# Encoder trunk: another order of the second output projection's quarters, and the last head's weights turned by VectorE and GpSimd

## The chip, the cores and the metric

The kernel runs on one core of a Trainium2 chip, in one launch. The metric is the device time of that launch in microseconds.

## The reference

The input is one sequence of 256 tokens of 2048 channels in float32. It passes two layers and a last RMSNorm. Each layer is a mixer and an MLP with a squared ReLU, both behind an RMSNorm and both added to the residual. The first mixer is dilated attention in 12 heads beside Fourier mixing. The second, which matters here, is differential attention in 8 heads: each has two softmax maps of 256x256 and values of 256 columns. Cut to what matters:

```python
p = softmax(logits + bias)                 # two maps a head
a = p[:, :, 0] - lam * p[:, :, 1]
o = einsum('bhqk,bkhe->bqhe', a, v)        # v: 256 columns a head
o = rmsnorm(o, subln_g) * (1.0 - lambda_init)
x = x + o.reshape(B, S, 2048) @ w_out      # the second output projection
x = x + square(relu(rmsnorm(x, g) @ w1)) @ w2
```

## The kernel before

**Split numbers.** Every large product is made of three matmuls in a rounded float32 form (fp32r): each operand is a sum of a high and a low part, and the product is high x high + high x low + low x high. ScalarE makes the high part of the weights (`split_hi`, L465, a copy that rounds), VectorE the low part (`split_lo`, L800, a subtraction). The weights stream from HBM in units of 1 MB, one after another in the order of the array `weights`, through a ring `raw` of four slots; the split parts go to rings `w_hi` and `w_lo` of four halves. So ScalarE may make a half's high part only when TensorE has used the half that lies four back (`w_used`), VectorE's low part follows (`hi_ready`), TensorE waits for it (`lo_ready`), and SP's queue loads a new unit when the low part of the unit four back is done.

**The four programs.** Each engine runs a list of units written out by hand, in the same order. `quarter(u, before, first, second)` of ScalarE and of VectorE splits the two halves of the unit two places ahead of TensorE's, and does small steps before them (`before`), between them (`first`) and behind them (`second`). TensorE's `quarter(..., middle, late, after)` does the 24 matmuls of a unit in two halves; each half treats the first 128 tokens and then the other 128, and small steps can stand between the halves (`middle`), between the tokens of the second half (`late`) or behind (`after`). Instructions of an engine run in order, so a step that waits holds all behind it.

**The second output projection** (`wide_stage(U_OUT1, ...)`, TensorE L1338 to L1340) has four column groups of 512 columns; each needs all 16 tiles of `mid`, the heads' outputs in feature-major order, in four quarters of four tiles. A head makes two tiles; the last head (head 7 of this layer, number 19 of both) makes tiles 14 and 15, wanted by a group's fourth quarter. Before, the order is group 0 quarters 0 to 3, then group 1, 2 and 3. The last head is finished while group 0 runs:

- `scores1(1, 7)` on TensorE, the softmax and `combine(7)` on VectorE and ScalarE make its weights `attn`.
- The weights must be turned (tokens against keys). For all other heads `turn_attn` is a VectorE transpose within 32x32 blocks (L1031), GpSimd moves the 16 blocks (`exchange_attn`, L409), and ScalarE (`copy_attn`, L557) and VectorE (`lo_attn`, L962) split the result in two pieces of 256 columns. For the last head alone TensorE turns them with four transposes (L1407) into `ps_attn_t`, and ScalarE (L561) and VectorE (L966) split it in one piece each.
- `attend1(7)` (L1384) multiplies them with the values into `ps_o`; `o_squares(7)` (L736), `head_norm(7)` (L1189, GpSimd's power in `output_inverse` L432, L1197) normalise; TensorE's `turn_output(7)` (L1617) turns the result; `hi_att1(7)` (L747) and `lo_att1(7)` (L1208) write the tiles 14 and 15.

**Behind a finished group** VectorE adds it to the residual (`add_group`, L909, two adds), turns its tokens with `turn_x` in four parts of four transposes (L894), and with ScalarE splits the four turned tiles for the MLP (`turned_hi` L501, `turned_lo` L869); ScalarE squares its tokens for the norm (`squares`, L507).

Of the kernel before, what the change touches and what calls it, by code (L numbers as in the profile page):

```python
# [13 lines left out]
P = 128  # L14
# [36 lines left out]

VECTOR1 = LEAN1


# [75 lines left out]
def trunk(nc, first_x, x_fm, x_tok, opening, weights, final_gain, subln, lambdas, positions, w_fnet,  # L130
          channel_dft, position_dft, identity, out):
    ctx = ExitStack()
    with ctx:
# [6 lines left out]
        def sem(name):  # L140
            return ctx.enter_context(nc.semaphore(name))
# [118 lines left out]
        qk_hi, qk_ready = sem("qk_hi"), sem("qk_ready")  # L260
        pt_ready, pt_copied, pt_split = sem("pt_ready"), sem("pt_copied"), sem("pt_split")
        attn_blocked, attn_turned = sem("attn_blocked"), sem("attn_turned")
# [31 lines left out]
        def columns(g):  # L294

            return slice(g * WIDE, (g + 1) * WIDE)

        def by_vector(n):

            return n < A_HEADS + VECTOR1  # L300

        def vector_turns(n):

            return min(n, A_HEADS + VECTOR1)

        def tensor_turns(n):

            return n - vector_turns(n)

# [76 lines left out]
        def _(pool):  # L386
# [25 lines left out]
            def exchange_attn(n):  # L412

                pool.wait_ge(attn_blocked, vector_turns(n) + 1)
                if n:
                    pool.wait_ge(pt_split, n)
                spread_quadrants(turned_attn, attn_blocks0 if n < A_HEADS else attn_blocks1, attn_turned)
# [8 lines left out]
            def output_inverse(h):  # L426

                pool.wait_ge(omean_ready, h + 1)
                pool.wait_ge(attn_turned, QUADS * QUADS * vector_turns(A_HEADS + h + 1))
                if h:  # L430
                    pool.wait_ge(out_turned, QUADS * QUADS * min(h, VECTOR1))
                pool.tensor_tensor(o_inv, o_mean, minus_half[:], ALU.pow).then_inc(oinv_ready, 1)  # L432
# [6 lines left out]
            for h in range(C_HEADS):  # L439
                if h < VECTOR1:  # L440
                    exchange_attn(A_HEADS + h)
                output_inverse(h)
                if h < VECTOR1:
                    exchange_output(h)
# [10 lines left out]
        def _(act):  # L455
# [95 lines left out]
            def copy_attn(n):  # L551
                def step():
                    act.wait_ge(o_ready, n)
                    if by_vector(n):
                        act.wait_ge(attn_turned, QUADS * QUADS * (vector_turns(n) + 1))
                        for kt in range(QT):
                            ins = act.activation(token_blocks(attn_t[:, 0, kt, :]), turned_rows(turned_attn, kt), ACT.Copy)  # L557
                        ins.then_inc(pt_copied, 1)
                    else:
                        act.wait_ge(pt_ready, tensor_turns(n) + 1)  # L560
                        act.activation(attn_t[:, 0, :, :], ps_attn_t[:, :, ::-1], ACT.Copy).then_inc(pt_copied, 1)  # L561
                return step
# [190 lines left out]
            for h in range(C_HEADS):  # L753
# [9 lines left out]
                if h < LEAN1:  # L763
# [5 lines left out]
            end = C_HEADS - 1  # L769
            wide_stage(U_OUT1, G_OUT1, N_FFN1,  # L770
                       (dict(first=[exps(1, A_HEADS + 2 * end + 1, HEADS - 1)]), dict(first=[copy_attn(HEADS - 1), hi_att1(end - 1)]),
                        dict(before=[o_squares(end)], first=[hi_att1(end)]), none))
            feed_forward(act, 1, up_group, down_group)
# [21 lines left out]
        def _(dve):  # L795
# [161 lines left out]
            def lo_attn(n):  # L957
                def step():
                    dve.wait_ge(pt_copied, n + 1)
                    if by_vector(n):  # L960
                        for kt in range(QT):
                            ins = dve.tensor_tensor(token_blocks(attn_t[:, 1, kt, :]), turned_rows(turned_attn, kt),  # L962
                                                    token_blocks(attn_t[:, 0, kt, :].bitcast(F32)), ALU.subtract)
                        ins.then_inc(pt_split, 1)
                    else:
                        dve.tensor_tensor(attn_t[:, 1, :, :], ps_attn_t[:, :, ::-1], attn_t[:, 0, :, :].bitcast(F32),  # L966
                                          ALU.subtract).then_inc(pt_split, 1)
                return step
# [55 lines left out]
            def turn_attn(n):  # L1024

                def step():
                    k = vector_turns(n)
                    dve.wait_ge(attn_ready, QT * (n + 1))
                    if k:
                        dve.wait_ge(attn_turned, QUADS * QUADS * k)  # L1030
                    dve.transpose(blocks_out(attn_blocks0 if n < A_HEADS else attn_blocks1), blocks_in(attn_of(n))  # L1031
                                  ).then_inc(attn_blocked, 1)
                return step
# [22 lines left out]
            for h in range(A_HEADS):  # L1056
# [12 lines left out]
                if h == BIAS_FIRST:  # L1069
                    dve.wait_ge(bias_rest, 16 * QT)  # L1070
                softmax = [score_rows(0, h, QT * h, h), normalise(h)] + ([turn_attn(h)] if by_vector(h) else [])
                if g >= 0:
# [89 lines left out]
            def combine(h):  # L1162

                def step():
                    n = A_HEADS + 4 * h
                    dve.wait_ge(exp_done, QT * A_HEADS + 4 * (h + 1))
                    dve.wait_ge(attn_ready, QT * (A_HEADS + h))
                    dve.reciprocal(row_inv[:], row_sum[:]).then_inc(soft_steps, 1)
                    dve.wait_ge(soft_steps, n + 1)
                    dve.tensor_scalar(lam_inv[:], row_inv[:, 1, :], neg_lam[:], None, ALU.mult  # L1170
                                      ).then_inc(soft_steps, 1)
                    for t in range(QT):
                        dve.tensor_scalar(part0[:, t, :], probs[:, 0, t, :], row_inv[:, 0, t:t + 1], None, ALU.mult
                                          ).then_inc(soft_steps, 1)
                    dve.wait_ge(soft_steps, n + 4)
                    if h and by_vector(A_HEADS + h - 1):
                        dve.wait_ge(attn_blocked, vector_turns(A_HEADS + h))
                    else:
                        dve.wait_ge(pt_ready, tensor_turns(A_HEADS + h))
                    for t in range(QT):  # L1180
                        dve.scalar_tensor_tensor(attn[:, t, :], probs[:, 1, t, :], lam_inv[:, t:t + 1],
                                                 part0[:, t, :], ALU.mult, ALU.add).then_inc(attn_ready, 1)
                return step
# [46 lines left out]
            for h in range(C_HEADS):  # L1230
# [14 lines left out]
                if h < LEAN1:  # L1245
# [5 lines left out]
            end = C_HEADS - 1  # L1251
            wide_stage(U_OUT1, G_OUT1, N_FFN1, out_banks,
                       (dict(first=[scores1(1, end), combine(end)]), dict(before=[lo_attn(HEADS - 1)], first=[lo_att1(end - 1)]),
                        dict(before=[head_norm(end)], first=[lo_att1(end)])))
            dve.wait_ge(qk_ready, 2 * A_HEADS + 4 * C_HEADS)
# [42 lines left out]
        def _(pe):  # L1298
# [88 lines left out]
            def scores(m, qk, read):  # L1387

                def step():
# [6 lines left out]
                    ins.then_inc(scores_ready, 1)  # L1396
                return step

            def turn_attn(n):

                def step():
                    pe.wait_ge(attn_ready, QT * (n + 1))
                    if n > A_HEADS + VECTOR1:
                        pe.wait_ge(mid_ready, MID_ATT1 + 2 * (n - A_HEADS))
                    for kt in range(QT):
                        for t in range(QT):
                            ins = pe.transpose(ps_attn_t[:, kt, t * P:(t + 1) * P],  # L1407
                                               attn[:, t, kt * P:(kt + 1) * P], ident[:])
                    ins.then_inc(pt_ready, 1)
                return step  # L1410
# [231 lines left out]
            for h in range(C_HEADS):  # L1642
# [9 lines left out]
                if h < LEAN1:  # L1652
# [4 lines left out]
            end = C_HEADS - 1  # L1657
            wide_stage(U_OUT1, G_OUT1, out_banks,
                       ((bank_read(v_split, QT * (3 + C_HEADS // V_HEADS1)), narrow_free(W_FF1 - 1)),
                        (bank_read(scores_read, HEADS + C_HEADS), bank_read(scores_read, HEADS + C_HEADS)),  # L1660
                        both(QT * (G_OUT1 + 1)), both(QT * (G_OUT1 + 2))),
                       MID_ATT1, (dict(middle=[scores1(1, end)]),
                                  dict(late=[turn_attn(HEADS - 1)], after=[attend1(end)]),
                                  dict(after=[turn_output(end)]), none))
            feed_forward(pe, 1, up_group, down_group)
# [46 lines left out]
def weight_units(w_in, w_out0, ff1, ff2, w_qkv, w_out1):  # L1712
# [27 lines left out]
    for h in range(C_HEADS):  # L1740
        units += [t[2 * h], t[n + 2 * h], t[2 * h + 1], t[n + 2 * h + 1]]
        if h < LEAN1:
            group_v, part = values_of(h)
            units += values[group_v][part:part + 2]
    units += groups(w_out1) + mlp(ff1[1], ff2[1])
    return np.ascontiguousarray(opening), np.stack(units)
# [62 lines left out]
```

## Time and profile before

| | us |
|---|---|
| median of 3 runs | 2121.62 |
| lowest and highest run | 2121.31, 2122.38 |
| the profiled execution, its own time | 2121.17 |
| its span in the trace | 2119.4 |
| TensorE busy | 2110.4 |
| VectorE busy | 1561.0 |
| ScalarE busy | 1037.8 |
| GpSimd busy | 226.3 |

The profile is one execution. Its span runs from the first to the last instruction that the trace shows; the time of the run is 1.77 us longer. In the rows below times are microseconds from the start of the span. An idle time in brackets is that of the engine just ahead of the instruction, with what ended it. PE is TensorE, DVE is VectorE, ACT is ScalarE, POOL is GpSimd; L and a number is a line of the kernel before.

### The profile page before, as it was taken

Reading aid. Unit: us, or ns where it says so; the run is one execution under the profiler, and the core shown is the slowest. Engines: PE = TensorE matmul, PEld = TensorE weight load, DVE = VectorE, ACT = ScalarE, POOL = GpSimd, SP = SyncE. Lnnn points to the kernel's source line nnn. Section 1 sums busy time; section 2 is a strip of 40 time slices with the busy share of each in tenths; the row PEclk is TensorE's granted clock in tenths of the full one; section 3 lists DMA queues with packets and bytes.
Section 4 is the critical chain, followed back from the end, with each engine's and each line's share of the span. In section 5 each row is a group of like instructions: output and inputs, shape, how many; then the busy total and the mean of one; then the engine's idle time right before and its main releaser. Section 6 shows DMA issues by size and latency. Waiting matters only on the chain.

```text
span 2119.4 us, 26973 instructions
## 1 busy us (share of the span) xinstructions
PE 2110.4 (100%) x9926; PEld 1767.5 (83%) x9926; DVE 1561.0 (74%) x2264; ACT 1037.8 (49%) x1385; POOL 226.3 (11%) x444
## 2 busy tenths in 40 slices
PE   9999999999999999999999999999999999999998
PEld 8888888888888888888888888888888888888887
DVE  7888788864774685579878888897756856764875
ACT  6544455543543453454545555555435534544543
POOL 1444400000000000000015353100000000000000
PEclk9999999999999999999999999999999999999999
DMA  9644446555555555555544444455555555555453
GB/s 335 237 179 167 171 176 227 193 203 194 198 192 188 190 187 209 185 201 182 197 178 179 178 179 163 177 198 199 198 189 189 183 213 180 199 199 195 183 218 119
DMA packets 63601, 409.36 MB, mean 193 GB/s; under 512 B 6677, under 2 KB 12565, under 8 KB 15482
## 3 DMA queue, kind: packets, MB, share of 16 engines
q1 hardware_dynamic: 60304, 402.42, 51.9%
q10 hardware_dynamic: 2730, 3.55, 0.5%
q8 instruction: 78, 1.28, 0.2%
q0 software_dynamic: 448, 1.77, 0.2%
q14 instruction: 41, 0.34, 0.0%
HBM read 405.58 MB, written 2.14 MB: 192 GB/s over the span
## 4 chain that ended last, share of the span: by engine, by line
PE 99%; issue 0%; DMA 0%; DVE 0%; ACT 0%; POOLq 0%; POOL 0%; DVEq 0%; ACTq 0%
PE acc L1306 11%; PE ps_scores L1338 7%; PE ps_scores L1339 7%; PE ps_scores L1340 7%; PE acc L1339 6%; PE acc L1338 6%; PE acc L1340 6%; PE acc L1310 5%; PE ps_v L1338 4%; PE ps_v L1339 4%; PE ps_v L1340 4%; PE ps_aux L1338 3%; PE ps_aux L1339 3%; PE ps_aux L1340 3%; PE ps_o L1338 3%; PE ps_attn_t L1339 3%
## 5 line engine op out<-in xcount | busy, mean ns | idle before, releaser
L800 DVE TENSOR_TENSOR w_lo<-raw,w_hi 128x1024 fp32r<-128x1024 f32 x744 | 907.0, 1230 | 385.3 <-ACT w_hi L465 379.2
L465 ACT ACTIVATE w_hi<-raw 128x1024 fp32r<-128x1024 f32 x744 | 782.3, 1057 | 719.8 <-PE acc L1340 224.4
L1306 PE MATMUL acc<-gx,w_hi 128*128 128x512 f32 x960 | 302.8, 397 | 0.0
L1117 DVE STREAM_TRANSPOSE logits<-bias 32x256 f32<-32x256 f32 x512 | 223.3, 436 | 75.6 <-ACT bias L695 67.3
L1338 PE MATMUL ps_scores<-w_hi,mid 128*128 128x512 f32 x640 | 249.0, 389 | 0.0
L1339 PE MATMUL ps_scores<-w_lo,mid 128*128 128x512 f32 x640 | 249.0, 389 | 0.0
L1340 PE MATMUL ps_scores<-w_hi,mid 128*128 128x512 f32 x640 | 249.0, 389 | 0.0
L1310 PEld LDWEIGHTS acc<-gx,w_lo 128*128 128x128 f32 x960 | 180.3, 188 | 42.6
L1310 PE MATMUL acc<-gx,w_lo 128*128 128x256 f32 x960 | 188.9, 278 | 0.0
L1306 PEld LDWEIGHTS acc<-gx,w_hi 128*128 128x128 f32 x960 | 147.3, 189 | 1.4 <-issue 0.5
L1340 PEld LDWEIGHTS ps_scores<-w_hi,mid 128*128 128x128 f32 x640 | 120.1, 188 | 25.0
L1338 PEld LDWEIGHTS ps_scores<-w_hi,mid 128*128 128x128 f32 x640 | 120.1, 188 | 24.9
L1339 PEld LDWEIGHTS ps_scores<-w_lo,mid 128*128 128x128 f32 x640 | 120.1, 188 | 24.9
L1339 PE MATMUL ps_aux<-w_lo,gx 128*128 128x512 f32 x320 | 124.7, 390 | 0.0
L1338 PE MATMUL ps_aux<-w_hi,gx 128*128 128x512 f32 x320 | 124.7, 390 | 0.0
L1340 PE MATMUL ps_aux<-w_hi,gx 128*128 128x512 f32 x320 | 124.5, 389 | 0.0
L1338 PE MATMUL acc<-w_hi,mid 128*128 128x512 f32 x312 | 121.7, 390 | 0.0
L1338 PE MATMUL ps_v<-w_hi,mid 128*128 128x512 f32 x312 | 121.6, 390 | 0.0
L1340 PE MATMUL ps_v<-w_hi,mid 128*128 128x512 f32 x312 | 121.4, 389 | 0.0
L1339 PE MATMUL ps_v<-w_lo,mid 128*128 128x512 f32 x312 | 121.4, 389 | 0.0
L1340 PE MATMUL acc<-w_hi,mid 128*128 128x512 f32 x312 | 121.4, 389 | 0.0
L1339 PE MATMUL acc<-w_lo,mid 128*128 128x512 f32 x312 | 121.4, 389 | 0.0
(221 smaller groups left out, 3281.8 us busy)
## 6 DMA issues: line engine op xcount, KB each, us to landing
raw<-weights_dram SPq DMA_DIRECT2D x372, 1024.0 KB, 4.8
raw<-opening_dram SPq DMA_DIRECT2D x5, 512.0 KB, 8.0
bias<-bias_line SPq DMA_DIRECT2D x2, 1024.0 KB, 9.4
x<-x_tok_dram SPq DMA_DIRECT2D x2, 1024.0 KB, 12.0
bias<-bias_line ACTq DMA_DIRECT2D x2, 1024.0 KB, 8.4
raw<-opening_dram SPq DMA_DIRECT2D x5, 256.0 KB, 5.4
bias<-x_fm_dram SPq DMA_DIRECT2D x5, 256.0 KB, 8.1
bias<-bias_line SPq DMA_DIRECT2D x2, 512.0 KB, 13.4
```

What stands on the lines that cost most here:

```text
L465: act.activation(w_hi[:, n % RING, :], raw[:, u % RAW_SLOTS, part * HALF:(part + 1) * HALF], ACT.Copy).then_inc(hi_ready, 1)
L800: dve.tensor_tensor(w_lo[:, n % RING, :], raw[:, u % RAW_SLOTS, part * HALF:(part + 1) * HALF], w_hi[:, n % RING, :].bitcast(F32), ALU.sub ...
L1117: ins = dve.transpose(turned_blocks[j * QUAD:(j + 1) * QUAD, :, :, i, :], hidden_blocks[i * QUAD:(i + 1) * QUAD, :, :, j, :])
L1306: pe.matmul(acc[w % 2][:], w_hi[:, n % RING, j * P:(j + 1) * P], gx[:, kt, :], start=kt == 0, stop=False)
L1310: ins = pe.matmul(acc[w % 2][:, SEQ:], w_lo[:, n % RING, i * P:(i + 1) * P], gx[:, kts[i], 0:SEQ], start=False, stop=kts[i] == KT - 1)
L1338: pe.matmul(banks[t], hi, w_hi[:, n % RING, cols], start=at == 0, stop=False)
L1339: pe.matmul(banks[t], hi, w_lo[:, n % RING, cols], start=False, stop=False)
L1340: ins = pe.matmul(banks[t], lo, w_hi[:, n % RING, cols], start=False, stop=at == KT - 1)
```

## The change

The 16 quarters of the second output projection are taken in another order: quarters 0 to 2 of column group 0, quarters 0 to 2 of group 1, the fourth quarter of group 0, the fourth quarter of group 1, and then groups 2 and 3 as before. The array `weights` is permuted in the same way. The list of small steps of each engine is written out anew for the 16 places (`out1_tasks`): `attend1(7)` stands between the halves of place 4, `turn_output(7)` in the second half of place 5, and the steps of groups 0 and 1 are laid out from place 6 on. TensorE's `turn_attn` is gone, with its semaphore `pt_ready`: the last head's weights take the way of all other heads over VectorE and GpSimd. The functions `by_vector`, `vector_turns` and `tensor_turns`, which told the two ways apart, are gone.

```diff
+OUT1_ORDER = [(g, q) for g in range(2) for q in range(3)] + [(g, 3) for g in range(2)] + \
+             [(g, q) for g in range(2, COL_GROUPS) for q in range(4)]
...
@@ gpsimd
             def exchange_attn(n):
-                pool.wait_ge(attn_blocked, vector_turns(n) + 1)
+                pool.wait_ge(attn_blocked, n + 1)
...
             for h in range(C_HEADS):
-                if h < VECTOR1:
-                    exchange_attn(A_HEADS + h)
+                exchange_attn(A_HEADS + h)
                 output_inverse(h)
...
@@ scalar
             def copy_attn(n):
                 def step():
                     act.wait_ge(o_ready, n)
-                    if by_vector(n):
-                        act.wait_ge(attn_turned, QUADS * QUADS * (vector_turns(n) + 1))
-                        for kt in range(QT):
-                            ins = act.activation(token_blocks(attn_t[:, 0, kt, :]), turned_rows(turned_attn, kt), ACT.Copy)
-                        ins.then_inc(pt_copied, 1)
-                    else:
-                        act.wait_ge(pt_ready, tensor_turns(n) + 1)
-                        act.activation(attn_t[:, 0, :, :], ps_attn_t[:, :, ::-1], ACT.Copy).then_inc(pt_copied, 1)
+                    act.wait_ge(attn_turned, QUADS * QUADS * (n + 1))
+                    for kt in range(QT):
+                        ins = act.activation(token_blocks(attn_t[:, 0, kt, :]), turned_rows(turned_attn, kt), ACT.Copy)
+                    ins.then_inc(pt_copied, 1)
...
-            wide_stage(U_OUT1, G_OUT1, N_FFN1,
-                       (dict(first=[exps(1, A_HEADS + 2 * end + 1, HEADS - 1)]), dict(first=[copy_attn(HEADS - 1), hi_att1(end - 1)]),
-                        dict(before=[o_squares(end)], first=[hi_att1(end)]), none))
+            out1_tasks = {0: dict(first=[exps(1, A_HEADS + 2 * end + 1, HEADS - 1)]), 1: dict(first=[hi_att1(end - 1)]),
+                          3: dict(second=[copy_attn(HEADS - 1)]), 4: dict(first=[o_squares(end)]),
+                          5: dict(first=[hi_att1(end)]),
+                          7: dict(first=[squares(N_FFN1, G_OUT1, 0)]),
+                          8: dict(first=[turned_hi(N_FFN1, 0)], second=[squares(N_FFN1, G_OUT1 + 1, 1)]),
+                          10: dict(first=[turned_hi(N_FFN1, 1)]),
+                          12: dict(first=[squares(N_FFN1, G_OUT1 + 2, 2)]), 13: dict(first=[turned_hi(N_FFN1, 2)])}
+            for i in range(KT):
+                quarter(U_OUT1 + i, **out1_tasks.get(i, none))
...
@@ vector
-            wide_stage(U_OUT1, G_OUT1, N_FFN1, out_banks,
-                       (dict(first=[scores1(1, end), combine(end)]), dict(before=[lo_attn(HEADS - 1)], first=[lo_att1(end - 1)]),
-                        dict(before=[head_norm(end)], first=[lo_att1(end)])))
+            def added(i, g):
+                return add_group(U_OUT1 + i, G_OUT1 + g, g, out_banks)
+
+            def turned_part(g, i):
+                return turn_x(N_FFN1, G_OUT1 + g, g, i)
+
+            out1_tasks = {0: dict(first=[scores1(1, end), combine(end), turn_attn(HEADS - 1)]),
+                          1: dict(first=[lo_att1(end - 1)]), 3: dict(second=[lo_attn(HEADS - 1)]),
+                          4: dict(second=[head_norm(end)]), 5: dict(second=[lo_att1(end)]),
+                          6: dict(first=[added(6, 0), turned_part(0, 0)], second=[turned_part(0, 1)]),
+                          7: dict(first=[added(7, 1), turned_part(0, 2)], second=[turned_part(0, 3)]),
+                          8: dict(first=[turned_lo(N_FFN1, 0), turned_part(1, 0)], second=[turned_part(1, 1)]),
+                          9: dict(first=[turned_part(1, 2)], second=[turned_part(1, 3)]),
+                          10: dict(first=[turned_lo(N_FFN1, 1)]),
+                          11: dict(first=[added(11, 2), turned_part(2, 0)], second=[turned_part(2, 1)]),
+                          12: dict(first=[turned_part(2, 2)], second=[turned_part(2, 3)]),
+                          13: dict(first=[turned_lo(N_FFN1, 2)]),
+                          15: dict(first=[added(15, 3), turned_part(3, 0)], second=[turned_part(3, 1)])}
+            for i in range(KT):
+                quarter(U_OUT1 + i, **out1_tasks.get(i, none))
...
@@ tensor
-                       MID_ATT1, (dict(middle=[scores1(1, end)]),
-                                  dict(late=[turn_attn(HEADS - 1)], after=[attend1(end)]),
-                                  dict(after=[turn_output(end)]), none))
+            out1_tasks = {0: dict(middle=[scores1(1, end)]), 4: dict(middle=[attend1(end)]),
+                          5: dict(late=[turn_output(end)])}
+            for i, (g, q) in enumerate(OUT1_ORDER):
+                quarter(U_OUT1 + i, q, mid, out_banks[g], first_rows_done, free=out1_free[g],
+                        tiles=(mid_ready, MID_ATT1) if g == 0 else None, **out1_tasks.get(i, none))
...
@@ weight_units
-    units += groups(w_out1) + mlp(ff1[1], ff2[1])
+    out1 = groups(w_out1)
+    units += [out1[4 * g + q] for g, q in OUT1_ORDER] + mlp(ff1[1], ff2[1])
```

## Rows read from the trace of the kernel before

**Rows 1.** The page: busy time of the engines, and the granted clock in 40 slices

```profile
PE 2110.4 (100%) x9926; PEld 1767.5 (83%) x9926; DVE 1561.0 (74%) x2264; ACT 1037.8 (49%) x1385; POOL 226.3 (11%) x444
...
PEclk9999999999999999999999999999999999999999
```

**Rows 2.** Timeline of TensorE in the projection: start, us, engine, line, operation, count [idle before]

```profile
1335.21 0.60 PE L1407 MATMUL ps_attn_t<-ident,attn 128*128 128x128 f32 x4
...
1335.88 0.39 PE L1339 MATMUL acc<-w_lo,mid 128*128 128x512 f32 x1
...
1336.80 0.40 PE L1340 MATMUL acc<-w_hi,mid 128*128 128x512 f32 x1
1337.38 1.62 PE L1384 MATMUL ps_o<-v_tok,attn_t 128*128 128x256 f32 x12 [0.18 <-DVE attn_t L966]
...
1350.20 0.39 PE L1338 MATMUL ps_scores<-w_hi,mid 128*128 128x512 f32 x1
```

**Rows 3.** Timeline of VectorE in the projection (columns as above)

```profile
1336.54 0.69 DVE L966 TENSOR_TENSOR attn_t<-ps_attn_t,attn_t 128x512 fp32r<-128x512 f32 x1 [0.29 <-ACT attn_t L561]
...
1340.46 0.17 DVE L1189 TENSOR_SCALAR o_stats<-o_stats 128x2 f32<-128x2 f32 x1
1341.43 0.88 DVE L1197 TENSOR_SCALAR pos_dft<-ps_o,o_stats 128x256 f32<-128x256 f32 x2 [0.81 <-POOL o_stats L432]
...
1345.81 0.88 DVE L1208 SCALAR_TENSOR_TENSOR mid<-ps_attn_t,sub_gain,mid 128x256 fp32r<-128x256 f32 x2 [1.65 <-ACT mid L747]
...
1348.83 1.23 DVE L800 TENSOR_TENSOR w_lo<-raw,w_hi 128x1024 fp32r<-128x1024 f32 x1 [0.85 <-ACT w_hi L465]
1349.97 0.68 DVE L909 TENSOR_TENSOR x<-x,ps_v 128x512 f32<-128x512 f32 x1
1350.57 0.68 DVE L909 TENSOR_TENSOR x<-x,acc 128x512 f32<-128x512 f32 x1
1351.29 1.78 DVE L894 STREAM_TRANSPOSE logits<-x 32x256 f32<-32x256 f32 x4
1353.10 1.23 DVE L800 TENSOR_TENSOR w_lo<-raw,w_hi 128x1024 fp32r<-128x1024 f32 x1
1354.36 1.78 DVE L894 STREAM_TRANSPOSE logits<-x 32x256 f32<-32x256 f32 x4
...
1363.47 1.67 DVE L869 SCALAR_TENSOR_TENSOR gx<-logits,head,gx 128x256 fp32r<-128x256 f32 x4
1365.05 2.35 DVE L800 TENSOR_TENSOR w_lo<-raw,w_hi 128x1024 fp32r<-128x1024 f32 x2
1367.82 1.23 DVE L800 TENSOR_TENSOR w_lo<-raw,w_hi 128x1024 fp32r<-128x1024 f32 x1 [0.42 <-ACT w_hi L465]
1370.59 1.23 DVE L800 TENSOR_TENSOR w_lo<-raw,w_hi 128x1024 fp32r<-128x1024 f32 x1 [1.55 <-ACT w_hi L465]
...
1428.82 1.67 DVE L869 SCALAR_TENSOR_TENSOR gx<-logits,head,gx 128x256 fp32r<-128x256 f32 x4
```

**Rows 4.** GpSimd's copies: timeline rows, and one line's durations in ns (min/median/max)

```profile
1299.82 10.23 POOL L409 COPY turned_attn<-bias 32x128 f32<-32x128 f32 x16
...
1301.05 9.00 POOL L409 COPY turned_attn<-bias 32x128 f32<-32x128 f32 x15
...
1329.03 7.72 POOL L409 COPY bias<-bias 32x128 f32<-32x128 f32 x16 [5.44 <-DVE bias L1219]
...
L409 POOL COPY turned_attn<-bias x112: 283/289/1370, 1082.9 to 1308.9; 32x128 f32<-32x128 f32 x112
```

**Rows 5.** Timeline of ScalarE at the end of the projection's first column group

```profile
1347.74 1.06 ACT L465 ACTIVATE w_hi<-raw 128x1024 fp32r<-128x1024 f32 x1 [1.02 <-PE acc L1340]
1350.40 1.06 ACT L465 ACTIVATE w_hi<-raw 128x1024 fp32r<-128x1024 f32 x1 [1.60 <-PE acc L1340]
```

**Rows 6.** Timeline of VectorE for head 18 of the same layer

```profile
1298.95 0.71 DVE L1031 STREAM_TRANSPOSE bias<-attn 128x512 f32<-128x512 f32 x1
...
1311.31 0.75 DVE L962 TENSOR_TENSOR attn_t<-turned_attn,attn_t 128x256 fp32r<-128x256 f32 x2
```

More of the change, by code:

```diff
@@ L260, in trunk @@
         qk_hi, qk_ready = sem("qk_hi"), sem("qk_ready")
-        pt_ready, pt_copied, pt_split = sem("pt_ready"), sem("pt_copied"), sem("pt_split")
+        pt_copied, pt_split = sem("pt_copied"), sem("pt_split")
         attn_blocked, attn_turned = sem("attn_blocked"), sem("attn_turned")
@@ L296, in columns @@
             return slice(g * WIDE, (g + 1) * WIDE)
[L298 to L308, printed above, removed]
         def attn_of(n):
@@ L428, in output_inverse @@
                 pool.wait_ge(omean_ready, h + 1)
-                pool.wait_ge(attn_turned, QUADS * QUADS * vector_turns(A_HEADS + h + 1))
+                pool.wait_ge(attn_turned, QUADS * QUADS * (A_HEADS + h + 1))
                 if h:
@@ L959, in step @@
                     dve.wait_ge(pt_copied, n + 1)
[L960 to L967, printed above, removed]
+                    for kt in range(QT):
+                        ins = dve.tensor_tensor(token_blocks(attn_t[:, 1, kt, :]), turned_rows(turned_attn, kt),
+                                                token_blocks(attn_t[:, 0, kt, :].bitcast(F32)), ALU.subtract)
+                    ins.then_inc(pt_split, 1)
                 return step
@@ L1026, in step @@
                 def step():
-                    k = vector_turns(n)
                     dve.wait_ge(attn_ready, QT * (n + 1))
-                    if k:
-                        dve.wait_ge(attn_turned, QUADS * QUADS * k)
+                    if n:
+                        dve.wait_ge(attn_turned, QUADS * QUADS * n)
                     dve.transpose(blocks_out(attn_blocks0 if n < A_HEADS else attn_blocks1), blocks_in(attn_of(n))
@@ L1070, in _ @@
                     dve.wait_ge(bias_rest, 16 * QT)
-                softmax = [score_rows(0, h, QT * h, h), normalise(h)] + ([turn_attn(h)] if by_vector(h) else [])
+                softmax = [score_rows(0, h, QT * h, h), normalise(h), turn_attn(h)]
                 if g >= 0:
@@ L1175, in step @@
                     dve.wait_ge(soft_steps, n + 4)
[L1176 to L1179, printed above, removed]
+                    dve.wait_ge(attn_blocked, A_HEADS + h)
                     for t in range(QT):
@@ L1396, in step @@
                     ins.then_inc(scores_ready, 1)
[L1397 to L1409, printed above, removed]
                 return step
@@ L1657, in _ @@
             end = C_HEADS - 1
[L1658 to L1661, printed above, removed]
-                       MID_ATT1, (dict(middle=[scores1(1, end)]),
-                                  dict(late=[turn_attn(HEADS - 1)], after=[attend1(end)]),
-                                  dict(after=[turn_output(end)]), none))
+            out1_free = ((bank_read(v_split, QT * (3 + C_HEADS // V_HEADS1)), narrow_free(W_FF1 - 1)),
+                         (bank_read(scores_read, HEADS + C_HEADS), bank_read(scores_read, HEADS + C_HEADS)),
+                         both(QT * (G_OUT1 + 1)), both(QT * (G_OUT1 + 2)))
+            out1_tasks = {0: dict(middle=[scores1(1, end)]), 4: dict(middle=[attend1(end)]),
[3 more added lines that the diff above has]
+                        tiles=(mid_ready, MID_ATT1) if g == 0 else None, **out1_tasks.get(i, none))
             feed_forward(pe, 1, up_group, down_group)
```

## The prediction

> **What bounds the kernel now.** I read the busy table first, then the granted clock, then the stage by engine. [rows 1] say that TensorE is busy all the time and that its clock stands at the upper of its two levels (2.4 GHz) in every slice; so the time is the sum of TensorE's instructions, and an edit counts only where it removes TensorE work, or makes TensorE wait. The profiled run took 2121.17 us, 1.77 us more than its span of 2119.4 us; the median of the runs is 2121.62 us, 0.45 us above it. I make the sum on the profiled run and add that 0.45 at the end. 0.2% (4.24 us) is about what a measurement of this kernel can tell from no change.
>
> In the timeline of TensorE [rows 2] the reader is to see the four transposes of the last head, and the only gap of the stage ahead of `attend1`. I call the 16 quarters of the projection slots 0 to 15, and T(i) the moment at which the first matmul after slot i could start. A slot is 24 matmuls, two halves of 12. The adds of two neighbouring column groups start at 1349.97 and, 1.14 us behind the `w_lo` of 1370.59, at 1371.73 [rows 3]: four slots take 21.76 us, a slot 5.44, a half 2.72, a matmul 0.227. VectorE [rows 3] must make one `w_lo` a half (1.23 us), and the work of the finished group lies between them. Its idle time in a group is 0.42 + 1.55 = 1.97 us of 21.76: all the slack there is.
>
> **What is removed.** The four transposes: the first starts at 1335.21, and the second matmul behind them at 1335.88, where 1335.21 + 0.227 = 1335.44 would do: 0.44 us [rows 2]. The gap ahead of `attend1` goes too: 1337.38 against 1336.80 + 0.227 = 1337.03, 0.35 us. Nothing else of TensorE goes: upper bound of the gain 0.79 us, 0.04%. ScalarE's and VectorE's single copies of 512 columns become two of 256, priced below. On the Trainium skill: the page "VectorE: DVE Perf Modes", section "Rules for kernel authors", advises TensorE for a 128x128 transpose whose result may stand in PSUM, which speaks against this change; the rows agree that TensorE's path is the short one (0.44 us against the 10.23 us of GpSimd's copies in [rows 4]), and by it the change has nothing to win beyond the bound just given.
>
> **What is added on VectorE and GpSimd.** T(3) comes earlier than 1350.20, the start of group 1 now [rows 2], by the 0.35 us gap, `attend1` (12 matmuls of half the columns, about 1.4 us) and two sets of transposes (0.88): 1347.5. `turn_attn(19)` is one transpose of 0.71 us [rows 6] on weights that were ready by 1335.21 [rows 2]; the `w_lo` behind it ends by 1337.2, and slot 2's second half needs it at T(3) - 8.16 = 1339.3. Cost 0, under 2.1 us of cover. GpSimd then copies 16 blocks, behind `exchange_output(6)`, which ends at 1336.75; the like copies took 10.23 us [rows 4], so 1347.0. ScalarE asks for them behind its `w_hi`, at T(3) + 0.20 + 1.06 = 1348.8, so they are hidden by 1.8 us; behind them on GpSimd is only `output_inverse(7)`, due at 1357.6 by (b) below. SP's queue and the loads keep their order (only the contents of `weights` are permuted); a load waits for the `w_lo` of four units earlier, and even with VectorE 2 us late it is issued some 10 us ahead of its use.
>
> **Three new waits at the slots' seams.** In all three ScalarE and VectorE do the small step `second`, that is behind the split of the slot's second half, and that split waits until TensorE has finished the slot. The common start of the chain: ScalarE's `w_hi` starts 0.20 after T (1350.40 against 1350.20), takes 1.06, VectorE follows 0.03 later (1347.74 + 1.06, 1348.83), and the instruction behind `w_lo` starts 1.14 after it (1349.97) [rows 2, 3, 5]: T + 2.43. A result on VectorE frees TensorE 0.15 later (1336.54 + 0.69 to 1337.38) [rows 2, 3].
> (a) `attend1(7)` stands between the halves of slot 4, at T(3) + 2.72. `lo_attn(19)` is behind the split of slot 3: 2.43 + 0.75 (two pieces, [rows 6]) + 0.15 = T(3) + 3.33. ScalarE's two pieces run under `w_lo`. Wait 0.61 us.
> (b) `turn_output(7)` stands in slot 5 behind 18 matmuls, at T(4) + 4.08. `head_norm(7)` is behind the split of slot 4: 2.43, then from the mean to the end of the norm 1.85 (1340.46 to 1341.43 + 0.88 [rows 3], with GpSimd's power between), and 0.15: T(4) + 4.43. Wait 0.35 us.
> (c) Slot 6's second half wants the last head's two tiles at T(5) + 2.72. `lo_att1(7)` is behind the split of slot 5: 2.43 + 0.88 (1345.81 [rows 3]) + 0.15 = T(5) + 3.46. Wait 0.74 us.
> Together 1.70 us. Each could be 0 only if the split did not wait for TensorE, and no row of the stage shows that; so I take them whole.
>
> **The bunched column groups.** Groups 0 and 1 now end one slot apart (T(6), T(7)), and VectorE turns both before slot 11. Counting from T(6): the second add waits for the slot's end, so the first turn starts at 0.20 + 0.72 (1350.57 to 1351.29) = 0.92. The pitches [rows 3]: a turn of four 1.81, a `w_lo` with a turn behind it 1.26, any other `w_lo` 1.14, both adds and the way to the turn 1.32, `turned_lo` 1.58, and 1.71 where a turn is behind it (1.67 of its own and 0.04). Up to the end of the `w_lo` for slot 15's first half there are 12 turns (21.72), 8 splits of the first kind (10.08), 5 of the second (5.70), 2 pairs of adds (2.64), `turned_lo` 1.71 + 1.58, and the last split itself 1.23: 44.66. With 0.92 and 0.15 that is T(6) + 45.73. TensorE comes to slot 15 at T(6) + 8 x 5.44 = 43.52. So it is made 2.2 us late in all. It comes in pieces: by the same count slot 11 is some 0.5 late, slot 12 some 1.1, slots 14 and 15 the rest. After slot 15 it is over: VectorE is then some 0.7 us further behind than now, and group 3's last tiles, now made at 1428.82 + 1.67 [rows 3], 15 us after T(15), are wanted first at T(15) + 16.3. From there the feed-forward stage has its own pauses. The lower bound of this term is 0 (if splits and turns overlapped fully with what TensorE has in its ring), the upper 2.2 + 3 x 0.42 = 3.5 us (R3). I take 2.2, since all its pitches are from rows of the same work.
>
> **The sum.** -0.79 + 1.70 + 2.2 = +3.1 us on 2121.17, and against the median 2121.62 + 3.1 = 2124.7 us, 0.15% more, within what can be told from no change.
>
> **The rivals.**
> R1, only the gain: the waits do not show and it is 2121.62 - 0.79 = 2120.8. For it: TensorE waits almost nowhere now. Against: each wait is a chain of rows.
> R2, the seams but not the bunching: 2121.62 + 0.91 = 2122.5. For it: two units of weights are split ahead. Against: 44.66 us of VectorE work in 43.5 us of TensorE work.
> R3, slower by over 0.2%, by ScalarE: its `turned_hi` waits for the last turn of a group and stands ahead of a `w_hi`, and VectorE already sits idle for a `w_hi`, 0.42 us once a group (at 1367.82 in [rows 3]). Should that stay in each of three groups though VectorE has no slack, the sum is 3.1 + 1.3 = +4.4, 2126.0. It decides from 1.14 us in all. Against: by the order the `w_hi` is ready some 0.1 us before VectorE asks.
> R4, slower by over 0.2%, by GpSimd: its copy takes 283 ns at best and 1370 ns at worst, and from 1299.82 to 1301.05 one copy went by in 1.23 us, the length of a `w_lo` [rows 4]. If that held for all 16, the exchange would take 16 x 1.23 = 19.7 us, end at 1356.5, and ScalarE, which wanted it at 1348.8, would pass 7.7 us on to `attend1`: 2121.62 + 3.1 + 7.7 = 2132.4. It decides from an exchange of 11.9 + 1.1 = 13 us. Against: VectorE works some 7.3 of the 12 us from 1336.8 (five splits, and about 1.2 for `lo_att1(6)`), and the rest alone holds 16 copies of 289 ns. The Trainium skill ("SBUF — State Buffer", section "SBUF: two separate sides") says that VectorE instructions with two SBUF inputs and GpSimd take a shared pair of ports by an exclusive lock, each for a whole instruction; the trace agrees with it in the 1370 ns copy, and R4 is what the rule would do at its worst.
>
> **Chances.** Forecast 0.68, R1 0.05, R2 0.12, R3 0.10, R4 0.05. The forecast, R1 and R2 lie within 0.2% but for a little, so: faster 0.01, same 0.84, slower 0.15. The range leaves out R1 and R4 and takes in R2 and R3 with some noise of the runs: 2121.3 to 2126.5 us. The likeliest value is 2124.7.
>
> **What would show it.** In the profile after: no TensorE transposes at L1407; a gap of 0.6 us ahead of the `attend1` matmuls, 0.35 ahead of `turn_output`, 0.7 ahead of slot 6's second half, each released by VectorE; no gap until slot 11; then gaps of 0.3 to 0.4 us at the halves of slots 11, 12, 14 and 15, released by `w_lo`, about 2.2 in sum; VectorE without idle time from T(6) to slot 15; GpSimd's 16 copies ending before 1348.8. Wrong it would be if GpSimd's copies ended later than that, if gaps showed in the feed-forward stage behind, or if TensorE's granted clock left its upper level.

## The result and the profile after

The changed kernel takes 2124.81 us (median of 22 runs, 2124.51 to 2125.6), the kernel before, run beside it, 2121.6 us (22 runs, 2121.26 to 2122.38). The ratio is 1.0015, with a 95% interval of 1.0009 to 1.0021: 3.2 us slower, less than the 0.2% taken as the bound of "no change", though the interval leaves out 1. The forecast was 2124.7 us.

The page of the changed kernel, span and busy time of the engines:

```profile
span 2123.0 us, 26986 instructions
...
PE 2112.7 (100%) x9922; PEld 1767.3 (83%) x9922; DVE 1561.7 (74%) x2266; ACT 1037.4 (49%) x1386; POOL 234.8 (11%) x460
...
PEclk9999999999999999999999999999999999999999
```

Against [rows 1], TensorE has four instructions less, and the clock is as it was; GpSimd has the 16 copies more. So the 3.2 us are waits. They are to be found in the timeline of TensorE. Two matmuls follow each other at 0.227 us where nothing is waited for.

```profile
1350.31 0.39 PE L1343 MATMUL ps_scores<-w_hi,mid 128*128 128x512 f32 x1
1351.15 1.66 PE L1387 MATMUL ps_o<-v_tok,attn_t 128*128 128x256 f32 x12 [0.45 <-DVE attn_t L954]
1352.64 0.40 PE L1341 MATMUL ps_scores<-w_hi,mid 128*128 128x512 f32 x1
...
1359.24 0.39 PE L1343 MATMUL ps_scores<-w_hi,mid 128*128 128x512 f32 x1
1359.72 0.66 PE L1607 MATMUL ps_attn_t<-ident,pos_dft 128*128 128x128 f32 x4
1360.13 0.47 PE L1341 MATMUL ps_scores<-w_hi,mid 128*128 128x512 f32 x1
...
1364.10 0.39 PE L1343 MATMUL acc<-w_hi,mid 128*128 128x512 f32 x1
1364.96 0.50 PE L1341 MATMUL ps_v<-w_hi,mid 128*128 128x512 f32 x1 [0.47 <-DVE mid L1193]
1365.30 0.39 PE L1342 MATMUL ps_v<-w_lo,mid 128*128 128x512 f32 x1
...
1367.82 0.39 PE L1341 MATMUL ps_scores<-w_hi,mid 128*128 128x512 f32 x1
...
1386.63 0.39 PE L1343 MATMUL acc<-w_hi,mid 128*128 128x512 f32 x1
1386.98 0.50 PE L1341 MATMUL ps_v<-w_hi,mid 128*128 128x512 f32 x1
1387.31 0.39 PE L1342 MATMUL ps_v<-w_lo,mid 128*128 128x512 f32 x1
...
1389.61 0.39 PE L1343 MATMUL acc<-w_hi,mid 128*128 128x512 f32 x1
1390.05 0.51 PE L1341 MATMUL ps_v<-w_hi,mid 128*128 128x512 f32 x1
1390.39 0.40 PE L1342 MATMUL ps_v<-w_lo,mid 128*128 128x512 f32 x1
...
1413.10 0.39 PE L1343 MATMUL ps_scores<-w_hi,mid 128*128 128x512 f32 x1
1413.55 0.50 PE L1341 MATMUL ps_scores<-w_hi,mid 128*128 128x512 f32 x1
```

The reader is to see, first, 0.84 us where 0.227 would do ahead of `attend1` (0.61 too much), 0.48 ahead of `turn_output` (0.25) and 0.86 ahead of slot 6's second half (0.63). Second, what comes behind a wait is late as well: from the first matmul of 512 columns behind it to the second it is 0.34 us, not 0.227 (1364.96 to 1365.30). With that the three waits cost 0.68, 0.31 and 0.74: 1.73 us. It does not need a wait: behind the last head's four transposes in the kernel before, where nothing was waited for, it is 0.31 (1335.57 to 1335.88). Third, the groups of rows from 1386.63 on: the same small pattern, a wait of 0.1 to 0.2 and 0.11 behind it, stands at the start of seven halves (a and b are the first and second half of a slot), 10b (1386.98), 11a (1390.05), 11b, 12a, 14a, 14b and 15a (1413.55); by the same reading they cost 0.23, 0.33, 0.29, 0.34, 0.29, 0.33 and 0.33, in sum 2.14 us. The list of waits that the profile gives names none of the seven, nor the one ahead of `turn_output`, since the modelled end of the matmul before covers the gap: such waits must be read from the starts.

VectorE over the same stretch:

```profile
1350.25 0.75 DVE L954 TENSOR_TENSOR attn_t<-turned_attn,attn_t 128x256 fp32r<-128x256 f32 x2
...
1358.79 0.88 DVE L1182 TENSOR_SCALAR pos_dft<-ps_o,o_stats 128x256 f32<-128x256 f32 x2 [0.80 <-POOL o_stats L424]
...
1364.04 0.87 DVE L1193 SCALAR_TENSOR_TENSOR mid<-ps_attn_t,sub_gain,mid 128x256 fp32r<-128x256 f32 x2
...
1368.74 1.78 DVE L887 STREAM_TRANSPOSE logits<-x 32x256 f32<-32x256 f32 x4
...
1388.77 1.23 DVE L793 TENSOR_TENSOR w_lo<-raw,w_hi 128x1024 fp32r<-128x1024 f32 x1
...
1412.27 1.22 DVE L793 TENSOR_TENSOR w_lo<-raw,w_hi 128x1024 fp32r<-128x1024 f32 x1
```

Each wait of TensorE has its row: 1350.25 + 0.75 to 1351.15, 1358.79 + 0.88 to 1359.72, 1364.04 + 0.87 to 1364.96. From VectorE's end to TensorE's start it is 0.15 us ahead of `attend1`, but 0.05 at the other two. The `w_lo` of 1388.77 ends at 1390.00, 0.05 us ahead of the matmul at 1390.05, and that of 1412.27 at 1413.49, 0.06 us ahead of slot 15's first matmul. From 1368.74 to there VectorE has no idle time marked, where [rows 3] have 0.42 and 1.55 us a group. GpSimd:

```profile
1329.40 6.84 POOL L401 COPY bias<-bias 32x128 f32<-32x128 f32 x16 [5.44 <-DVE bias L1204]
1336.29 10.15 POOL L401 COPY turned_attn<-bias 32x128 f32<-32x128 f32 x16
```

The last head's copies take 10.15 us, as their like do in [rows 4], and end at 1346.44; ScalarE takes them up at 1348.98.

### The profile page after: what moved, and what is told of

It reads as the page before. It is cut to its first block, busy times and chain, and to the rows that moved or that the text cites. A ratio compares the mean times of both kernels' runs of the same rounds, so it can differ in the third digit from the quotient of the medians.

```text
span 2123.0 us, 26986 instructions
## 1 busy us (share of the span) xinstructions
PE 2112.7 (100%) x9922; PEld 1767.3 (83%) x9922; DVE 1561.7 (74%) x2266; ACT 1037.4 (49%) x1386; POOL 234.8 (11%) x460
## 3 DMA queue, kind: packets, MB, share of 16 engines
HBM read 405.58 MB, written 2.14 MB: 192 GB/s over the span
## 4 chain that ended last, share of the span: by engine, by line
PE 97%; DVE 2%; issue 1%; ACT 0%; DMA 0%; POOL 0%; POOLq 0%; DVEq 0%
PE acc L1309 11%; PE ps_scores L1341 7%; PE ps_scores L1343 7%; PE ps_scores L1342 7%; PE acc L1341 6%; PE acc L1343 6%; PE acc L1342 6%; PE acc L1313 5%; PE ps_v L1341 4%; PE ps_v L1343 4%; PE ps_v L1342 4%; PE ps_aux L1341 3%; PE ps_aux L1342 3%; PE ps_aux L1343 3%; PE ps_o L1343 3%; PE ps_attn_t L1341 3%
```

## The experiments

Each was timed beside the kernel before. Its median was 2121.58 us beside the runs of the first four experiments, 2121.69 beside "The groups further apart" and "`attend1` later in the kernel before", and 2121.73 beside "More copies" and the last two. The profile of the kernel before reaches the stage (`scores1` of the last head) at 1328.37 - 0.71 us, those of the others 0.1 to 1.2 us later; that spread is made in stages that no edit touches, so I compare gaps inside the stage, and medians outside it.

**The order alone.** The kernel before, with the new order and layout of the groups' steps; the last head keeps its transposes on TensorE.

```diff
-            wide_stage(U_OUT1, ...)
+            for i, (g, q) in enumerate(OUT1_ORDER):
+                quarter(U_OUT1 + i, q, ...)
+            # TensorE: 1: late=[turn_attn], after=[attend1]; 2: after=[turn_output]
+            # ScalarE, VectorE: last head in slots 1 and 2 as before, groups from slot 6 as in the changed kernel
```

> The kernel before with the new order of quarters and the changed kernel's layout of the groups' steps from slot 6 on; the last head keeps its transposes on TensorE and its steps in slots 0 to 2. My theory (bunching): VectorE owes the work of groups 0 and 1 at once, whatever way the last head takes, so TensorE waits 2.2 us for w_lo around slots 10 to 15 and the time is 2121.6 + 2.2 = 2123.8 us. Rival (the loss is in the last head's own chain): no w_lo waits, 2121.6 us, same as before.

Measured 2124.14 us (11 runs), ratio 1.0012 (1.0003 to 1.0021). In TensorE's timeline:

```profile
1385.77 0.39 PE L1366 MATMUL acc<-w_hi,mid 128*128 128x512 f32 x1
1386.28 0.50 PE L1364 MATMUL ps_v<-w_hi,mid 128*128 128x512 f32 x1
1386.62 0.40 PE L1365 MATMUL ps_v<-w_lo,mid 128*128 128x512 f32 x1
```

That is half 10b, 0.40 us late with what follows it. The same seven halves as in the changed kernel wait, 2.2 us in sum, and slots 3 to 9 show no gap. So the bunching costs its 2.2 us without the long way of the last head. The median is 2.56 us above that of before. Most of the 0.3 us beyond the gaps lies in the matmuls that follow: without a wait a half starts 2.720 us after the one before it, and the halves with a wait behind or ahead of them (10a to 12a, 13b to 15a) are 2.51 us longer in sum, that is 0.28 us over the seven waits with the 0.11 behind each.

**Fewer turns.** The changed kernel with 12 of group 1's 16 transposes left out, so that the MLP's input is not right in these columns.

```diff
-                    for j in range(QUADS):
+                    for j in range(1 if n == N_FFN1 and g == 1 else QUADS):
                         ins = dve.transpose(turned_blocks[...], x_blocks[...])
```

> The changed kernel with only one of the four transposes in each part of group 1's turn: 12 VectorE transposes, some 5.4 us, are left out, so the MLP's input is wrong in those columns. Theory (VectorE's work is the bound from slot 10 on): all w_lo waits go, 2124.8 - 2.2 = 2122.6 us, and the three waits at the seams stay. Rival (the waits come from ScalarE's turned_hi ahead of a w_hi, or from the loads): they stay, 2124.8 us, or shrink by less than 1 us.

Measured 2122.44 us (10 runs): 2.4 us less than the changed kernel. The waits of slots 4, 5 and 6 are there to 0.01 us (1.7 us in sum), and none behind them. VectorE has idle time again:

```profile
1385.99 1.22 DVE L793 TENSOR_TENSOR w_lo<-raw,w_hi 128x1024 fp32r<-128x1024 f32 x1 [0.16 <-ACT w_hi L456]
...
1393.60 1.23 DVE L793 TENSOR_TENSOR w_lo<-raw,w_hi 128x1024 fp32r<-128x1024 f32 x1 [0.22 <-ACT w_hi L456]
```

ScalarE's order and the loads were the same, so by themselves they do not make the seven waits; VectorE's amount of work does. ScalarE's `turned_hi`, which waits for a group's last turn, also comes sooner in this kernel; that it did not hold VectorE in the changed kernel is shown by VectorE's rows there, which have no idle time.

**The seams.** The changed kernel with the last head's small steps ahead of the split that waits for TensorE.

```diff
# ScalarE, then VectorE, then TensorE
-                          3: dict(second=[copy_attn(HEADS - 1)])
+                          3: dict(first=[copy_attn(HEADS - 1)])
-                          3: dict(second=[lo_attn(HEADS - 1)]), 4: dict(second=[head_norm(end)]), 5: dict(second=[lo_att1(end)]),
+                          3: dict(first=[lo_attn(HEADS - 1)]), 4: dict(first=[head_norm(end)]), 5: dict(first=[lo_att1(end)]),
-                          5: dict(late=[turn_output(end)])
+                          5: dict(middle=[turn_output(end)])
```

> The changed kernel with copy_attn/lo_attn (slot 3), head_norm (slot 4) and lo_att1 (slot 5) moved ahead of the split of the slot's second half, and turn_output between the halves of slot 5. Theory (seams): the three waits of 1.7 us in all came from standing behind a split that waits for TensorE, and vanish: 2124.8 - 1.7 = 2123.1 us, with the w_lo waits of about 2.2 us left. Rival (the waits come from GpSimd's copies, or from the length of the last head's chain itself): they move but stay, 2124.8 us.

Measured 2123.29 us (11 runs), ratio 1.0008 (0.9999 to 1.0017), 1.5 us less than the changed kernel. TensorE in slots 4 and 5:

```profile
1350.34 0.39 PE L1343 MATMUL ps_scores<-w_hi,mid 128*128 128x512 f32 x1
1350.56 1.58 PE L1387 MATMUL ps_o<-v_tok,attn_t 128*128 128x256 f32 x12
...
1357.21 0.39 PE L1343 MATMUL ps_scores<-w_hi,mid 128*128 128x512 f32 x1
1357.44 0.60 PE L1607 MATMUL ps_attn_t<-ident,pos_dft 128*128 128x128 f32 x4
```

0.22 and 0.23 us: no waits, and none ahead of slot 6's second half. The seven waits of VectorE's are all there (2.2 us). The three waits came from the place of the steps, not from the length of the last head's chain (`turn_output` was moved as well, six matmuls sooner).

**The way alone.** The changed kernel with the old order; `attend1` and `turn_output` as late as that order lets them.

```diff
+OUT1_ORDER = [(g, q) for g in range(COL_GROUPS) for q in range(4)]
# TensorE; ScalarE's and VectorE's steps of the last head stand between the splits of slot 3
-            4: dict(middle=[attend1(end)]), 5: dict(late=[turn_output(end)])
+            3: dict(middle=[attend1(end), turn_output(end)])
```

> The changed kernel with the old order of quarters: the last head goes over VectorE and GpSimd, and attend1 and turn_output stand between the halves of slot 3, the last place for them. Theory (the long way needs the new order): TensorE comes to attend1 at about 1344.7, GpSimd's copies end at about 1347, and the rest of the chain (two copies, norm, turn, tiles) has nothing beside it, so TensorE waits some 9.1 us; less the 0.79 us gained it is 2121.6 + 8.3 = 2129.9 us. No waits for w_lo behind it. Rival (the way is hidden in the old order too): 2120.8 us.

Measured 2133.04 us (4 runs), ratio 1.0052 (1.0037 to 1.0067). That is 3.1 us more than I expected. The first rows are TensorE's timeline, the last is one of a table by stretch, in which the first number behind the engines' busy times is the granted clock, as a share of full:

```profile
1345.50 0.39 PE L1337 MATMUL acc<-w_hi,mid 128*128 128x512 f32 x1
1349.11 2.90 PE L1381 MATMUL ps_o<-v_tok,attn_t 128*128 128x256 f32 x12 [3.23 <-DVE attn_t L951]
1354.82 0.66 PE L1601 MATMUL ps_attn_t<-ident,pos_dft 128*128 128x128 f32 x4 [2.81 <-DVE pos_dft L1179]
1357.32 0.79 PE L1335 MATMUL ps_v<-w_hi,mid 128*128 128x512 f32 x1 [1.84 <-DVE mid L1190]
1357.91 0.63 PE L1336 MATMUL ps_v<-w_lo,mid 128*128 128x512 f32 x1
1358.34 0.63 PE L1337 MATMUL ps_v<-w_hi,mid 128*128 128x512 f32 x1
...
1349.10:1362.20 13.10, 8.44 (x28) 6.86 (x29) 2.60 (x6) 1.68 (x6) 0.69 (x1) 0.63 0.06 25
```

From 1345.50 to 1357.32 are 11.8 us, of which a matmul, `attend1` and the transposes need 2.1 at the full clock; 9.7 us are left where 9.1 were expected. They hold more than waits: the clock falls to its lower level (1.2 GHz) during the first wait (granted 1.00 from 1345.9 to 1348.5, 0.50 from 1348.6 to 1351.9), so `attend1` takes 2.90 us where it takes 1.58 to 1.66 in the other kernels, some 1.3 us more. The waits proper are about 8.4 us, 0.7 less than expected. The clock comes back from 1352.1 to 1355.3 and is at 0.50 again until 1362.2, a mean of 0.63 in this stretch; the matmuls behind the last wait follow each other at 0.43 us instead of 0.227, some 2.4 us for the 12 of them. So the long way needs the new order, as the theory says, and the mechanism that I missed is the clock, which costs about 3.7 us.

**More copies.** The changed kernel with 8 more copies on GpSimd.

```diff
+                if n == HEADS - 1:
+                    for i in range(2):
+                        for j in range(QUADS):
+                            pool.tensor_copy(attn_blocks0[...], attn_blocks1[...])
                 spread_quadrants(turned_attn, ...)
```

> The changed kernel with 8 more copies of the same size on GpSimd ahead of the last head's 16 (into a tile that nothing reads any more). In the changed kernel the 16 end at 1346.44 and ScalarE wants them at 1348.98, so 2.5 us are covered. Theory: free copies take 0.34 us, and two w_lo of VectorE (1346.45 and 1349.11) each hold one for 1.2 us, so the copies end at about 1351.2, 2.2 us late: 2124.8 + 2.2 = 2127.0 us. Rival (nothing covers them, 0.64 us each as the 16 took): 2124.8 + 5.1 = 2129.9 us. Rival (the cover is longer): 2124.8 us.

Measured 2127.67 us (8 runs, 2126.5 to 2128.24), 2.9 us more than the changed kernel. The profiled run is the fastest of them, 2126.5 us. GpSimd, and TensorE at `attend1`:

```profile
1336.51 6.17 POOL L412 COPY attn<-bias 32x128 f32<-32x128 f32 x8
1342.73 8.32 POOL L401 COPY turned_attn<-bias 32x128 f32<-32x128 f32 x16
...
1350.52 0.39 PE L1348 MATMUL ps_scores<-w_hi,mid 128*128 128x512 f32 x1
1352.81 1.62 PE L1392 MATMUL ps_o<-v_tok,attn_t 128*128 128x256 f32 x12 [1.90 <-DVE attn_t L959]
```

The copies end at 1351.05 (1351.2 expected), 4.4 us later than in the changed kernel if both are counted from `scores1`, and move `attend1` by 1.45 us only: there is a cover of 3.0 us. I had read 2.5; ScalarE starts its two pieces 1.9 us late, and 0.4 of it is slack between them and `attend1`. The same 16 copies take 8.32 us here and 10.15 in the changed kernel. Beside the former VectorE spends 3.7 us on instructions with two SBUF inputs (three `w_lo`), beside the latter some 7.3 us (five `w_lo` and `lo_att1`). The Trainium skill ("SBUF — State Buffer", section "SBUF: two separate sides") describes a pair of ports that GpSimd and VectorE's instructions with two SBUF inputs lock against each other for a whole instruction; the trace agrees, with copies of 283 to 1370 ns [rows 4]. Two runs, the profiled one and one of 2126.84 us, have a mean granted clock of 1.000 and 0.999; the other six 0.998, and they take 2127.51 to 2128.24. That fits a lower clock behind the wait of 2.1 us, at a price of about 1.1 us, in most of the runs; no trace of such a run was taken, so where its clock was lower is not shown.

**The groups further apart.** The changed kernel with the order (0,0) (0,1) (0,2) (1,0) (1,1) (0,3) (1,2) (1,3), the rest as it was; `attend1` between the halves of slot 4, `turn_output` behind slot 4, and the last head's small steps ahead of the second split.

```diff
+OUT1_ORDER = [(0, 0), (0, 1), (0, 2), (1, 0), (1, 1), (0, 3), (1, 2), (1, 3)] + ...
# VectorE, from slot 5 on
+  5: first=[added(5, 0), turned_part(0, 0)], second=[turned_part(0, 1)]
+  6: first=[turned_part(0, 2)], second=[turned_part(0, 3)]
+  7: first=[turned_lo(N_FFN1, 0), added(7, 1)], second=[turned_part(1, 0)]
+  8: first=[turned_part(1, 1)], second=[turned_part(1, 2)]
+  9: first=[turned_part(1, 3)], second=[turned_lo(N_FFN1, 1)]
```

> The changed kernel with the order group 0 quarters 0 to 2, group 1 quarters 0 and 1, group 0 quarter 3, group 1 quarters 2 and 3: the two groups end two slots apart more (slots 5 and 7) instead of one. attend1 between the halves of slot 4, turn_output behind slot 4, the last head's small steps ahead of the second split. Theory: starting group 0's work 5.4 us earlier is more than the 2.2 us that VectorE lacks, so no w_lo waits; one wait of 0.4 us ahead of turn_output; 2121.6 - 0.79 + 0.4 = 2121.2 us, faster than both kernels but by less than 0.1%. Rival (any order that leaves the four quarters in a row makes VectorE late, because the groups' work before slot 16 is what counts): w_lo waits of 1 us or more, 2122.5 us or above.

Measured 2121.11 us (11 runs), ratio 0.9998 (0.9988 to 1.0007). No wait for a `w_lo` is left, where the rival had 2122.5 us or more; the one wait of the stage is the one foreseen, 0.23 us ahead of `turn_output` and 0.06 behind.

**`attend1` later in the kernel before.**

```diff
-  1: dict(late=[turn_attn(HEADS - 1)], after=[attend1(end)]), 2: dict(after=[turn_output(end)])
+  1: dict(late=[turn_attn(HEADS - 1)]), 2: dict(middle=[attend1(end)], after=[turn_output(end)])
# ScalarE and VectorE, slot 2: o_squares and head_norm from before= to first=
```

> The kernel before with attend1(7) moved from behind slot 1 to between the halves of slot 2, and o_squares and head_norm of that head behind the first split of slot 2. Theory: the 0.35 us gap ahead of attend1 goes and none takes its place, as the norm ends some 0.6 us before turn_output behind slot 2: 2121.6 - 0.35 = 2121.25 us. Rival: the norm is now late for turn_output and the gap only moves, 2121.6 us or a little more.

Measured 2121.77 us (11 runs), ratio 1.0000 (0.9991 to 1.0009): no gain. TensorE:

```profile
1340.94 1.58 PE L1384 MATMUL ps_o<-v_tok,attn_t 128*128 128x256 f32 x12
...
1344.88 0.39 PE L1340 MATMUL acc<-w_hi,mid 128*128 128x512 f32 x1
1345.34 0.66 PE L1617 MATMUL ps_attn_t<-ident,pos_dft 128*128 128x128 f32 x4
1345.76 0.48 PE L1338 MATMUL ps_v<-w_hi,mid 128*128 128x512 f32 x1
```

The gap ahead of `attend1` is gone and stands ahead of `turn_output` (0.23 us and 0.06 behind it). So the rival was right. From the start of `attend1` to the transposes the chain takes 4.40 us, and between them lie 1.42 us of `attend1` and 2.72 of a half: 4.14. I had put the norm's end too early.

**`attend1` between the tokens of a half.** With that number, a hook in TensorE's `quarter` puts `attend1` six matmuls earlier, 1.36 us, so that 5.5 us lie between; in the order with the groups further apart, and in the kernel before.

```diff
-            def quarter(..., middle=(), late=(), after=(), order=range(KT)):
+            def quarter(..., middle=(), late=(), after=(), order=range(KT), early=()):
-                              late if part else (), done ...
+                              late if part else early, done ...
# groups further apart: 4: early=[attend1]; o_squares and head_norm of slot 4 from first= to before=
# kernel before: 2: early=[attend1], after=[turn_output]
```

> The staggered order again, with attend1(7) between the tokens of slot 4's first half (a hook that TensorE's quarter did not have), o_squares and head_norm of the last head ahead of slot 4's splits, and turn_output behind slot 4. In the run before it the norm's chain took 4.40 us from attend1's start to the transposes, and 4.14 us of matmuls lay between. Theory: with 1.36 us more between them the wait of 0.3 us goes and no other comes: 2121.1 - 0.3 = 2120.8 us. Rival (ScalarE's later split or the copies make attend1 itself wait at its earlier place): the wait moves to attend1, 2121.1 us or more.

> The kernel before with attend1(7) between the tokens of slot 2's first half, all else as before. Theory: 0.35 us ahead of attend1 goes, and the norm (4.4 us from attend1's start, with 5.5 us of TensorE's work between) is in time for turn_output behind slot 2: 2121.6 - 0.35 = 2121.3 us. Rival (each place has its own wait, as when it stood between the halves): 2121.6 us or more.

Measured 2120.58 us with the new order (11 runs, ratio 0.9995, 0.9986 to 1.0004) and 2121.18 us in the kernel before (11 runs, ratio 0.9998, 0.9989 to 1.0007). TensorE in the former:

```profile
1348.67 0.39 PE L1341 MATMUL ps_scores<-w_hi,mid 128*128 128x512 f32 x1
1348.89 1.58 PE L1385 MATMUL ps_o<-v_tok,attn_t 128*128 128x256 f32 x12
...
1354.19 0.39 PE L1341 MATMUL ps_scores<-w_hi,mid 128*128 128x512 f32 x1
1354.42 0.60 PE L1605 MATMUL ps_attn_t<-ident,pos_dft 128*128 128x128 f32 x4
```

No wait is left in the stage of either. The former has the lowest median of all: 1.15 us under the kernel before, by its runs (2120.26 to 2121.38 against 2121.24 to 2122.33), with an interval that still takes in 1. The transposes and the wait of before, with what stood behind the wait, explain 0.84 us of it; the rest is not placed.

**All kernels by the length of the stage.** In every trace the time from the first matmul of the MLP behind the projection to the last matmul is the same, 696.09 us. So what an edit does can be read from the start of `scores1` to that first matmul (1327.66 to 1415.48 in the kernel before), in one execution of each:

| | the stage, us | against before | medians, against before |
|---|---|---|---|
| before | 87.82 | | |
| changed | 91.09 | +3.27 | +3.21 |
| the order alone | 90.43 | +2.61 | +2.56 |
| fewer turns | 88.76 | +0.94 | +0.86 |
| the seams | 89.52 | +1.70 | +1.71 |
| the way alone | 99.11 | +11.29 | +11.46 |
| more copies (its fastest run) | 92.54 | +4.72 | +5.94 |
| groups further apart | 87.27 | -0.55 | -0.58 |
| `attend1` later, before | 87.78 | -0.04 | +0.08 |
| between the tokens, further apart | 86.98 | -0.84 | -1.15 |
| between the tokens, before | 87.50 | -0.32 | -0.55 |

## Why the prediction was right

**The gain, -0.79 us.** Right: both parts are gone from the timeline, and the two kernels without waits differ by 0.52 us in the stage (0.6 by the medians, 2120.58 and 2121.18) where the transposes alone are 0.44. With what stood behind the gap the gain is 0.84 us.

**The three seams, +1.70 us.** Measured 1.73: 0.68, 0.31 and 0.74 against 0.61, 0.35 and 0.74. Moving the steps ahead of the split took 1.5 us off. The mechanism is right, but that the sum agrees to 0.03 us is luck, since two errors cancel. The chain to the end of VectorE's step (T + 2.43, then the step) held at each; the 0.15 us from there to TensorE, read ahead of `attend1`, is 0.05 ahead of `turn_output` and of the tiles, so the gaps themselves are 1.49 us. And 0.06 to 0.11 us of each stand behind the wait, which I did not know.

**The bunching, +2.2 us.** Measured 2.14 in the changed kernel, and 2.2 with the order alone. The count itself can be checked: from T(6), the matmul at 1367.82, to slot 15's first at 1413.55 are 45.73 us, the figure that the prediction adds up. One detail was wrong: the first late half is 10b, at slot 10, where I had slot 11. The prediction's own pitches make the `w_lo` of 10b 0.14 us late (T(6) + 19.18 against 3.5 slots, 19.04), which I had not read off. ScalarE's `w_hi` (R3) never held VectorE in the changed kernel, and R2, no bunching, fell with the order alone.

**What was costed at nothing.** `turn_attn` on VectorE and GpSimd's copies are hidden: they ended at 1346.44, 0.6 us sooner than the 1347.0 I had, with 2.5 us of cover instead of 1.8. R4 needs copies that take 13 us or more, and the run with more copies shows what they cost then. No gap shows in the feed-forward stage behind.

**The sum.** 1.73 + 2.14 - 0.79 = 3.08 us by the gaps, 3.27 by the length of the stage, 3.21 by the medians, 3.1 forecast. The stage is longer than the gaps say because the matmuls from the third on behind a wait are late by some 0.03 us more.

## What to carry to other kernels

Where one engine is busy all the time, the helper engines' slack per stage is the budget of every reordering: here 1.97 us in 21.8, and two groups' work brought one slot apart overran it by 2.2 us, five times the 0.44 us of transposes that the change took away. A small step should stand ahead of the instruction that waits for the busy engine, not behind it; each of the three cost 0.3 to 0.7 us by its place. When a wait is moved, measure the chain it starts from its first to its last instruction (4.40 us here), and choose a place that leaves that much work between.

## What the runs showed of the hardware

- Behind a wait of TensorE the second matmul of 512 columns starts 0.34 us after the first, not 0.227; ten short waits cost about 1 us in this way. Behind four small transposes without a wait it is 0.31 us.
- In the kernel with a wait of 2.1 us six of eight runs have a lower mean clock (0.998) and take some 1.1 us longer. With waits of 3.2, 2.8 and 1.8 us close together the granted clock fell to 0.50 within the first, was 0.63 in the mean over 13 us, and matmuls followed each other at 0.43 us. The waits of 0.1 to 0.6 us of the changed kernel left it at 1.00.
- GpSimd's 16 copies of 32x128 took 6.84, 7.72, 8.32 or 10.15 us; the last two beside 3.7 and some 7.3 us of VectorE's instructions with two SBUF inputs.
